# Two row blocks of x per slot: high and low parts interleaved in the space that weight tiles reuse

### What is the reference?

```python
def reference(x, ...):            # x: (1, 512, 2048) float32, D_FF = 5632
    h = rms_norm(x, norm_mix)
    proj = h @ w_in                               # 2048 -> 2048
    u, v = proj[..., :1024], proj[..., 1024:]
    y_ssm = s5_mixer(u, ...)                      # diagonal complex recurrence over positions, then GLU
    y_pool = pool_mixer(v, ...)                   # trailing windows 2/4/8/16, a map per group
    x = x + concat([y_ssm, y_pool]) @ w_out       # 2048 -> 2048
    h = rms_norm(x, norm_ffn)
    x = x + (silu(h @ w_gate) * (h @ w_up)) @ w_down
    return rms_norm(x, norm_final)
```

### What was edited?

The parts of x lie in one tensor `H` of eight pieces of 8 KB. Piece i holds the high and the low parts of the blocks 2i and 2i + 1, and takes slot 6 + i. So slot 6 + i is free for late tiles once chunk 8 + i, half a tile of ("u", 1, .), has been used. The raw x of a block lands where its low part will be, as before; its transfer now waits for the early tile of the slots it touches, which is ("u", 0, 1) in slot 12 for the last quarter of x, and tile 12 of the stream is issued ahead of that quarter. The slots of the tiles in this region are dealt out anew.

```diff
--- before.py
+++ after.py
@@ -91,7 +91,7 @@
 PE_ORDER = [AT[t] for t in PE_FIRST] + list(range(41, TILES))
 
 PAIRED = range(65, TILES - 4)
-RAW_SLOT = [2, 3, 9, 16, 5, 4, 1, 16, 2, 0, 1, 5, 3, 5, 2, 0, 1, 2, 0, 5, 1, 0, 1, 2, 10, 7, 6, 3, 0, 12, 8, 13, 9, 6, 3, 1, 11, 14, 8, 0, 1, 6, 4, 18, 13, 19, 7, 16, 15, 17, 5, 11, 9, 2, 3, 12, 10]
+RAW_SLOT = [2, 3, 12, 16, 5, 4, 1, 16, 2, 0, 1, 5, 3, 5, 2, 0, 1, 2, 0, 5, 1, 0, 1, 2, 6, 7, 8, 3, 0, 9, 10, 11, 12, 8, 3, 1, 13, 14, 10, 0, 1, 8, 4, 18, 11, 19, 7, 16, 15, 17, 5, 13, 12, 2, 3, 9, 6]
 SLOTS = 20
 while len(RAW_SLOT) < PAIRED.start:
     RAW_SLOT.append(RAW_SLOT[-SLOTS])
@@ -193,9 +193,9 @@
     ident = cs[:, C_ID:C_ID + P]
 
 
-    H_hi = at("H_hi", [P, KT, SEQ], f32r, R_H)
-    H_lo = at("H_lo", [P, KT, SEQ], f32r, R_H + 32 * KB)
-    xs = at("xs", [P, KT, SEQ], f32, R_H + 32 * KB)
+
+    H = at("H", [P, KT // 2, 2, 2, SEQ], f32r, R_H)
+    xs = at("xs", [P, KT // 2, 2, 2, SEQ], f32, R_H)
 
 
     U = at("U", [P, 4, NW], f32, R_U)
@@ -475,7 +475,7 @@
                     wait_tile(sp, RAW_BEFORE[n])
                 if late(n) and not any(late(m) and RAW_SLOT[m] == slot for m in range(n)):
                     if slot in S_H:
-                        wait_tile(sp, AT["u", 1, (slot - 6) % 4])
+                        wait_chunk_used(sp, 8 + slot - S_H[0])
                     elif slot == S_HI:
                         wait_tile(sp, AT["u", 1, 3])
                     elif slot == S_RAW_B:
@@ -497,7 +497,9 @@
                 sp.dma_start(raw[slot][:, :], src).then_inc(raw_full[slot], 16)
 
             def load_x(q):
-                sp.dma_start(xs[:, 4 * q:4 * q + 4, :], xT[q]).then_inc(x_full[q], 16)
+                for slot in S_H[2 * q:2 * q + 2]:
+                    wait_early(sp, slot)
+                sp.dma_start(xs[:, 2 * q:2 * q + 2, 1, :, :], xT[q]).then_inc(x_full[q], 16)
 
             sp.dma_start(cs[:, :], small).then_inc(cs_full, 16)
             sp.dma_start(near[:, :], x_near).then_inc(xn_full, 16)
@@ -517,8 +519,8 @@
             load(10)
             load(11)
             load_x(2)
+            load(12)
             load_x(3)
-            load(12)
             load(13)
             load(14)
             load(15)
@@ -588,8 +590,7 @@
             def x_hi(k):
                 if k % 4 == 0:
                     act.wait_ge(x_full[k // 4], 16)
-                    wait_early(act, S_H[k // 4])
-                nc.scalar.activation(H_hi[:, k, :], xs[:, k, :], ACT.Copy, scale=gain[:, k:k + 1]).then_inc(h_hi, 1)
+                nc.scalar.activation(H[:, k // 2, 0, k % 2, :], xs[:, k // 2, 1, k % 2, :], ACT.Copy, scale=gain[:, k:k + 1]).then_inc(h_hi, 1)
 
             def rho(r):
 
@@ -892,8 +893,8 @@
 
             def x_lo_one(k):
                 dve.wait_ge(h_hi, k + 1)
-                nc.vector.scalar_tensor_tensor(out=H_lo[:, k, :], in0=xs[:, k, :], scalar=gain[:, k:k + 1],
-                                               in1=H_hi[:, k, :].bitcast(f32), op0=mult, op1=sub).then_inc(h_lo, 1)
+                nc.vector.scalar_tensor_tensor(out=H[:, k // 2, 1, k % 2, :], in0=xs[:, k // 2, 1, k % 2, :], scalar=gain[:, k:k + 1],
+                                               in1=H[:, k // 2, 0, k % 2, :].bitcast(f32), op0=mult, op1=sub).then_inc(h_lo, 1)
 
             def low_parts(*pieces):
 
@@ -1642,9 +1643,9 @@
                                     pe.wait_ge(own_out, 1)
                             ts_ = slice(P * blk, P * blk + P)
                             o = ps[:, blk, :]
-                            mm(o, H_hi[:, kt, ts_], w, start=kt == 0, stop=False)
-                            mm(o, H_hi[:, kt, ts_], wl, start=False, stop=False)
-                            ins = mm(o, H_lo[:, kt, ts_], w, start=False, stop=kt == KT - 1)
+                            mm(o, H[:, kt // 2, 0, kt % 2, ts_], w, start=kt == 0, stop=False)
+                            mm(o, H[:, kt // 2, 0, kt % 2, ts_], wl, start=False, stop=False)
+                            ins = mm(o, H[:, kt // 2, 1, kt % 2, ts_], w, start=False, stop=kt == KT - 1)
                             if s % 2 and blk == 3:
                                 ins.then_inc(w_used if s == 3 else half_used, 1)
                             between(n, 4 * s + blk)
@@ -1710,7 +1711,7 @@
     def given(name, shape):
         return nc.dram_tensor(name, shape, f32, kind="ExternalInput").ap()
 
-    args = [given("xT", (4, P, 4, SEQ)), given("x_near", (VT, D_MODEL)), given("x_rows", (4, P, D_MODEL)), given("x_own", (P, 2, NW)), given("weights", (weight_tiles(TILES), P, TILE)), given("couples", (len(PAIRED) // 2, P, 2 * TILE)), given("small", (P, C_SMALL)),
+    args = [given("xT", (4, P, 2, 2, SEQ)), given("x_near", (VT, D_MODEL)), given("x_rows", (4, P, D_MODEL)), given("x_own", (P, 2, NW)), given("weights", (weight_tiles(TILES), P, TILE)), given("couples", (len(PAIRED) // 2, P, 2 * TILE)), given("small", (P, C_SMALL)),
             given("blocks", (P, C_BLOCKS)), given("c_in", (P, 2, PAIRS, GCH)), given("norm_final", (2, 2 * NW)),
             nc.dram_tensor("out_rows", (P, 2, NW), f32, kind="ExternalOutput").ap()]
     emit(nc, *args)
@@ -1800,7 +1801,7 @@
         seen = np.zeros((SEQ, D_MODEL), np.float32)
         seen[FRONT - OWN * core:] = x[:OWN * (core + 1)]
         seen = np.concatenate([seen[OWN:], seen[:OWN]])
-        xT = np.ascontiguousarray(seen.T.reshape(4, 4, P, SEQ).transpose(0, 2, 1, 3))
+        xT = np.ascontiguousarray(seen.T.reshape(4, 2, 2, P, SEQ).transpose(0, 3, 1, 2, 4))
         near = np.ascontiguousarray(seen[HALO_AT:HALO_AT + VT])
         small = np.ascontiguousarray(np.concatenate(
             first + [pooling_matrices(core), np.tile(eye, (2, 2))], axis=1))
```

### Where does the old version spend its time?

One profiled execution on the slowest core, in us unless ns is written; L12 is line 12 of the kernel. 1 busy time (PEld: TensorE's weight loads), 2 busy tenths in 40 slices (PEclk: granted clock), 3 DMA queues, 4 the chain that ended last, 5 costly groups with the idle time before them and its releaser, 6 DMA issues.

```text
span 623.4 us, 8591 instructions; the slowest of 8 cores (616.8 to 623.4 us)
## 1 busy us (share of the span) xinstructions
PE 503.9 (81%) x3298; PEld 300.0 (48%) x3298; DVE 191.5 (31%) x515; ACT 92.0 (15%) x154; POOL 3.9 (1%) x8
## 2 busy tenths in 40 slices
PE   5999999998877399998758667677887868785884
PEld 2776776776534144655344443524444343443521
DVE  4787895999898712000000000000000000000001
ACT  3640575111301022000000000000000000000011
POOL 0010000000000000000000000000000000000000
PEclk9799999999898579999897888977777777878877
DMA  8988994159799999999999999999999999999991
GB/s 230 332 262 292 329 325 151 68 166 340 250 323 328 353 336 300 326 340 345 340 337 343 336 340 339 339 342 340 342 345 337 345 335 336 340 342 334 347 329 61
DMA packets 19159, 190.82 MB, mean 306 GB/s; under 512 B 2144, under 2 KB 2144, under 8 KB 2912
## 3 DMA queue, kind: packets, MB, share of 16 engines
q1 hardware_dynamic: 19120, 190.28, 90.7%
HBM read 189.74 MB, written 0.52 MB: 305 GB/s over the span
## 4 chain that ended last, share of the span: by engine, by line
PE 38%; DMA 35%; DVE 14%; issue 7%; another core or an unknown queue 3%; ACT 2%; DVEq 0%; SPq 0%; ACTq 0%
DMA couple<-couples 32%; PE ps L1476 28%; DMA raw<-weights 2%; DMA xs<-xT 2%; PE ps L1499 1%; PE ps L1534 1%; DVE lam_tmp L859 1%; PE ps L1645 1%; DVE hT L859 1%; PE ps L1647 1%; PE ps L1646 1%; DVE lam L1090 1%; DVE ZT L859 1%; DVE lam L859 1%
## 5 line engine op out<-in xcount | busy, mean ns | idle before, releaser
L1476 PE MATMUL ps<-couple,H 128*64 128x256 f32 x1088 | 154.8, 448 | 56.0 <-DMA couple<-couples 55.9
L1476 PEld LDWEIGHTS ps<-couple,H 128*64 128x64 f32 x1088 | 103.9, 161 | 110.3 <-issue 76.6
L1367 DVE SCALAR_TENSOR_TENSOR fr<-ps,fin,sl 128x256 f32<-128x256 f32 x11 | 5.3, 484 | 342.5 <-PE ps L1476 342.5
L1476 PE MATMUL ps<-couple,F 128*64 128x512 f32 x288 | 85.0, 744 | 20.1 <-DMA couple<-couples 20.1
L1476 PEld LDWEIGHTS ps<-couple,F 128*64 128x64 f32 x288 | 26.7, 166 | 67.3 <-issue 67.2
L1645 PE MATMUL ps<-w_hi,H_hi 128*128 128x512 f32 x128 | 54.5, 426 | 3.2 <-DVE w_lo L890 2.7
L1647 PE MATMUL ps<-w_hi,H_lo 128*128 128x512 f32 x128 | 50.8, 397 | 0.0
L1646 PE MATMUL ps<-w_lo,H_hi 128*128 128x512 f32 x128 | 50.8, 397 | 0.0
L1476 PE MATMUL ps<-raw,H 128*64 128x256 f32 x320 | 35.1, 380 | 0.0
L1645 PEld LDWEIGHTS ps<-w_hi,H_hi 128*128 128x128 f32 x128 | 24.6, 192 | 13.9 <-issue 8.9
L722 ACT COPY F<-ps 128x256 f32<-128x256 f32 x11 | 4.1, 372 | 183.7 <-PE ps L1484 183.7
(11 more groups left out here) (166 smaller groups left out, 401.2 us busy)
## 6 DMA issues: line engine op xcount, KB each, us to landing
couple<-couples SPq DMA_DIRECT2D x52, 2048.0 KB, 51.0
raw<-weights SPq DMA_DIRECT2D x65, 1024.0 KB, 13.1
xs<-xT SPq DMA_DIRECT2D x4, 1024.0 KB, 14.4
raw<-x_rows SPq DMA_DIRECT2D x4, 1024.0 KB, 12.7
bb<-blocks SPq DMA_DIRECT2D x1, 1536.0 KB, 12.9
near<-x_near SPq DMA_DIRECT2D x1, 640.0 KB, 6.7
c_in<-c_in SPq DMA_DIRECT2D x1, 512.0 KB, 16.9
res_row<-x_own SPq DMA_DIRECT2D x1, 512.0 KB, 8.2
```

What stands on the lines that cost most here:

```text
L1367: nc.vector.scalar_tensor_tensor(out=fr[r % 2][:, :], in0=ps[:, 4 + r % 2, 0:NW // 2], scalar=fin2[:, 4:5], in1=sl[r % 2][:, :], op0=mult, ...
L1476: ins = mm(ps[OWN * h:OWN * h + OWN, bank, at_:at_ + n], stationary, moving[:, n * h:n * h + n], start=first, stop=last)
```

### How fast was the old version?

| | |
|---|---|
| time, median of 3 (lowest to highest) | 621.89 us (620.42 to 622.12) |
| profiled execution: its time | 624.99 us |
| profiled execution: span of the slowest core (all cores) | 623.4 us (616.8 to 623.4) |
| busy: PE, DVE, ACT | 503.9 us (81%), 191.5 us (31%), 92.0 us (15%) |
| moved by DMA | 190.82 MB, mean 306 GB/s |
| chain that ended last, by engine | PE 38%, DMA 35%, DVE 14%, issue 7% |
| granted TensorE clock, mean of the slowest core | 0.864 of full speed |

### What was expected?

TensorE was taken to bound the kernel up to about 161 us and DMA from about 170 us; -2.7 + 2.4 us at the holes, 0 us in front and perhaps 0.2 us more gain gave 621.5 us, range 618.8 to 624.0 us.

### Did it help?

New time over old: 1.0033, so close to no change.

The changed kernel takes 623.79 us (median of 20 runs), the kernel before 621.84 us (median of 20). The ratio is 1.0033, 95% interval 1.0019 to 1.0047: about 2 us slower.

What follows compares the result with a forecast made beforehand.

Steps and rivals of the forecast that it cites:

- The kernel goes from a TensorE bound to a DMA bound: Whole kernel: TensorE nearly gapless up to about 161 us, DMA engines full from about 170 us to the end.
- Of the new slots only tiles 31 and 32 gain: End of the u tiles: the 160 us hole fills, the next grows as tile 33 still waits; sum about -0.3 us.
- The last quarter of x, issued at 65 us, lands near 70 us: Front: high parts slip one to two us, low parts cover it; 0 us, with a tail of up to 2 us.
- The rival: Front: x lands after 73 us, tables and u tiles slip 2 to 3 us, 624.3 us; slower by over 0.3%: 0.19.

### Why was the prediction wrong?

**Main cause.** The change makes the queue, which issues in order, hold the last quarter of x, 1 MB, until ("u", 0, 1) has been used, near 65 instead of 51 us. That MB and those behind it in the queue are needed by 70 to 80 us, and one of them is then late: here the pool tile (tile 14 of the stream, the weights of the pooling mixer), which stands behind x. Its slot was free: in a kernel that had it ahead of x in the queue, it was issued 13 us before x. The queue has also less in flight over a longer standstill: 2 instead of 3 MB are issued last ahead of it, it lasts 12.2 instead of 10.7 us, and the last of them lands 1.5 instead of 6.3 us after its end (means of 8 cores).

That front alone, with the old layout and slots, took 623.91 us against 621.96 us (ratio 1.0029, interval 1.0003 to 1.0055), as much as the whole change beside it (1.0037, 1.0014 to 1.0059). With the same order and without the wait the ratio was 1.0001 (0.9982 to 1.0020). The u tiles end 2.3 us later with the change (116.1 instead of 113.8 us from the issue of the third quarter of x to the first out tile, mean of 8 cores), and 1.9 us later with the front alone; without the wait it is 114.0 us. All of the 2.3 us is lost by the end of the pool products: from there to the first out tile it is 85.8 us with the change and 85.9 us before. 1.6 us are the longer wait for the pool tile, 0.3 us are products that ran slower behind it (the last section), and 0.4 us lie ahead of it and are not put down to one cause.

The steps of the prediction, one by one:

- *The kernel goes from a TensorE bound to a DMA bound at about 161 to 170 us.* Right. What the front loses is passed on whole: behind the first out tile the changed kernel takes 453.2 and 452.9 us in two traces, and two kernels without the wait take 453.1 and 452.9 us. One variant, which held tile 12 in place of x, took 451.7 us there, so that 1.2 us of its larger loss in front came back; no run says why.
- *Of the new slots only tiles 31 and 32 gain, they fill the hole at 160 us, and the hole behind them grows, since tile 33 waits for an out tile: -2.7 + 2.4 us.* The mechanism was right: tiles 31 and 32 moved from 3.5 and 2.6 us to 15.2 and 9.8 us ahead of the first out tile, and tile 33 didn't move. The growth was mis-sized. The prediction's own times, 168.7 and 166 us, give 2.7 us and no gain, where it wrote 2.4 us; measured on 8 cores, the first hole fell by 2.8 us and the second grew by 2.0 us (1.7 us in a second trace). On core 5, the idle DMA time from 157.5 to 172.5 us fell from 4.55 to 3.38 us (for each window 2.5 us times one minus the share, shares over 1 counted as 1), and none of that 1.2 us can be told in the time: see the 453 us above. With tile 31 alone moved forward in the kernel before, the hole moved by 5 us and the ratio was 1.0011 (0.9988 to 1.0034).
- *The last quarter of x, issued at 65 us, lands near 70 us, and its slip is covered: 0 us.* This is the step that failed. The landing itself was not far from the 5 us that it allowed for: ScalarE starts on this quarter 5.4 to 8.2 us after the issue (mean 6.8 us), up to 75.09 us, and TensorE's waits for the low parts of x, 0.34 to 0.89 us in four traces with x held, can't be told from the 0.31 to 0.63 us in four without. But the sum followed the transfer that was held and not those that stand behind it in the same queue. The pool tile was issued behind it, and TensorE waited 1.79 us for it in the mean, instead of 0.17 us. The term was put at 0 us and measured 2.3 us, 2.0 us in a second trace.
- *The rival: x lands after 73 us, VectorE's tables slip, 624.3 us.* The time was nearly that, the route was another, so that its price came near by luck. The route named there appeared only when the pool tile was put ahead of x: then TensorE waited for ScalarE's copy of the pooled columns (0.52 us) and VectorE's tables `lam` (0.86 us) and `pmx` (0.70 us), and the kernel was no faster than the changed one by more than the intervals can tell (ratio to before 1.0024, 1.0001 to 1.0047).

The needs of TensorE and ScalarE also tell why none of the orders tried with the change was a way around. x, tile 12 and the pool tile are all needed between 70 and 80 us, and each variant that held one of the three lost about 2 us or more: x with the pool tile behind it (1.9 to 2.3 us), x with the pool tile ahead (2.0 us), tile 12 (3.3 us), measured up to the first out tile against 113.8 us.

The Trainium skill, "DMA: Bandwidth & Descriptors", section "Anatomy of one DMA — SWDGE (gpsimd) path", says that a semaphore wait happens on the issuing sequencer ahead of the dispatch, and that the DMA engines only consume their queues. The traces of this case, whose queue is SyncE's, agree: on two cores, whose queues stood at the wait until 64.47 and 66.89 us, the DMA share from 60 to 70 us was 0.85 and 0.78, where it had been 0.99, and the pool tile, whose own slot was free, was not moved.

Left open: whether the interleaved layout costs anything in the front by itself. The packets of x became smaller (19671 instead of 19159 in all), but no kernel had the layout with all three transfers in time.

### What carries over to other kernels?

When a transfer in an in-order queue gets a new wait, price the transfers behind it as well: list what the queue has in flight at its next standstill and how long the standstill will be with the new wait, and who needs each piece when. Idle DMA time is only a sign: in the kernel with the pool tile ahead of x it was gone (share 0.98 on the core shown) and the loss was not. A slot that opens earlier is worth nothing while an earlier tile of the queue, or the tile behind it, waits for something else; look for the first gate behind the hole that is to be filled. And compare stretches between two fixed events on all cores, not whole spans, when the effect is a third of a per cent.

### What did the runs show of the hardware?

A wait of TensorE can cost more than its length. On core 3 of the changed kernel it waited 2.67 us for the pool tile, and the same 16 products that otherwise take 1.97 us took 3.47 us; the third number from the right of a window is the granted clock:

```profile
79.44 3.47 PE L1513 MATMUL ps<-raw,PL 128*64 128x256 f32 x16 [2.67 <-DMA raw<-weights]
76.40:79.40 3.00, 0.37 (x2) 0.00 (x0) 2.93 (x15) 0.45 (x1) 0.00 (x0) 1.00 0.94 336
79.40:82.80 3.40, 3.36 (x16) 1.98 (x16) 3.39 (x20) 0.00 (x0) 0.00 (x0) 0.55 1.01 364
```

The clock fell to about half, the 1.2 GHz level, in the stretch behind the wait: 1.5 us more. On core 6 a wait of 2.50 us was followed by products at full speed (1.97 us), with the clock at 1.00. In the two traces of the changed kernel and the one of its front alone, the products took 2.98 to 3.70 us behind waits of 1.99, 2.67, 2.90, 3.15 and 3.28 us, and 1.97 us behind 18 others of up to 2.64 us. So a wait of a given length doesn't say whether the clock will fall.
